# w_down's loads moved from SyncE's DMA queue to one that ScalarE issues

## The edit

SyncE no longer waits for the down product and no longer issues w_down's loads for experts 4 to 31; it issues gate and up alone. ScalarE issues them at the start of `collect`, right after its own wait for the down product of two experts earlier and before its two copies. Pack 0 is taken out of ScalarE's loop, since its first two `collect`s load nothing. Slots, semaphores and the counts waited for stay.

```diff
--- before.py
+++ after.py
@@ -511,8 +511,6 @@
                 for i, where in enumerate((first, second)):
                     sp.wait_ge(gu_done, 2 * pair + (i - 1))
                     load_gate_up(2 * pair + i, where)
-                    sp.wait_ge(down_done, 2 * pair + (i - 1))
-                    load_down(2 * pair + i, *where[2])
 
             with sp.Fori(2, OVER_AT // 2) as pair:
                 load_pair(pair)
@@ -793,22 +791,33 @@
                 act.wait_ge(gu_done, e + 1)
                 nc.scalar.activation(silu[:, i % 2, :], PS[:, B_GATE + i % 2, 0:P], ACT.Silu).then_inc(silu_ready, 1)
 
-            def collect(e, i):
+            def load_down(w, i):
+                s = (EVEN, ODD)[i % 2][2]
+                act.dma_start(slot[s], wd_d[bass.ds(w, 1)].rearrange("e p n -> p (e n)")).then_inc(loaded[s], 16)
+
+            def collect(e, i, load=True):
                 act.wait_ge(down_done, e + 1)
+                if load:
+                    load_down(e + 2, i)
                 for j in range(2):
                     ins = nc.scalar.activation(Y[SLOTS * i:SLOTS * (i + 1), D_STRIP * j:D_STRIP * (j + 1)],
                                                PS[SLOTS * j:SLOTS * (j + 1), B_DOWN + i % 2, 0:D_STRIP], ACT.Copy)
                 ins.then_inc(y_act, 1)
 
-            with act.Fori(0, PACKS - 1) as pack:
+            def expert_pack(pack):
                 e = PACK * pack
                 turn_combine(pack)
                 gate(e, 0)
                 gate(e + 1, 1)
                 for i in range(PACK):
-                    collect(e + i, i)
+                    collect(e + i, i, not isinstance(pack, int) or i >= 2)
                     if i + 2 < PACK:
                         gate(e + (i + 2), i + 2)
+
+            expert_pack(0)
+            with act.Fori(1, PACKS - 1) as pack:
+                expert_pack(pack)
+
             def split_half(n):
                 act.wait_ge(raw_loaded[n % RAW], 16 * (n // RAW + 1))
                 if n >= HI:
@@ -851,9 +860,9 @@
                         over_weights_turned(j)
                         over_gate(j)
                         over_collect(j)
-            collect(OVER_AT + 2, 2)
+            collect(OVER_AT + 2, 2, False)
             gate(OVER_AT + 3, 3)
-            collect(OVER_AT + 3, 3)
+            collect(OVER_AT + 3, 3, False)
 
             split_half(0)
             act.preload_act_table_set(SQRT_SET)
```

## What the kernel has to compute

```python
def hierarchical_moe(x, ...):
    ...  # routing: combine[n, g, e] holds a token's weight for each expert, zero for most
    out = jnp.zeros((n, D), dtype=x.dtype)
    for g in range(N_GROUPS):
        h = jax.nn.silu(jnp.einsum('nd,edf->nef', xt, w_gate[g])) * jnp.einsum('nd,edf->nef', xt, w_up[g])
        out = out + jnp.einsum('nef,efd->nd', h * combine[:, g, :, None], w_down[g])
    return out.reshape(B, S, D)
```

## The kernel as it stood

| | us |
|---|---|
| time, median of 3 runs | 1114.71 |
| the profiled execution's own time | 1114.88 |
| its span in the trace | 1113.1 |
| TensorE busy | 889.3 |
| VectorE busy | 530.1 |
| ScalarE busy | 360.0 |

### One profiled run, no edit

How to read it: one execution, slowest core, us unless ns; L and a number is a source line. 1 busy time by engine, 2 the same in 40 slices (tenths; PEclk the granted TensorE clock), 3 DMA queues, 4 the chain that set the end, 5 groups by cost and what they waited for, 6 DMA issues and landing times.

```text
span 1113.1 us, 17939 instructions
## 1 busy us (share of the span) xinstructions
PE 889.3 (80%) x7803; PEld 724.2 (65%) x7803; DVE 530.1 (48%) x832; ACT 360.0 (32%) x473; POOL 204.6 (18%) x90
## 2 busy tenths in 40 slices
PE   7987868656464747565687699998999989999997
PEld 6986865323242424233353599588899988988986
DVE  4553554202121212121222789999984756644542
ACT  5624212101010101010111544466466345524441
POOL 1041400000000000000000978404039920000000
PEclk9999869878797878787897699999999989999999
DMA  9860738999999999999999255234457544454520
GB/s 345 263 266 1 312 142 333 429 426 429 427 430 427 430 427 429 428 428 429 428 426 385 70 176 182 76 116 148 151 183 264 197 151 152 168 210 169 208 78 38
DMA packets 83794, 299.90 MB, mean 269 GB/s; under 512 B 9197, under 2 KB 47645, under 8 KB 71453
## 3 DMA queue, kind: packets, MB, share of 16 engines
q1 hardware_dynamic: 83021, 297.95, 68.1%
q0 software_dynamic: 576, 1.18, 0.4%
q10 hardware_dynamic: 144, 0.00, 0.0%
HBM read 298.07 MB, written 1.05 MB: 269 GB/s over the span
## 4 chain that ended last, share of the span: by engine, by line
PE 56%; DMA 29%; DVE 9%; ACT 3%; issue 2%; SPq 1%; DVEq 0%; ACTq 0%
DMA mem<-in_w_up 26%; PE PS L1693 12%; PE PS L1694 12%; PE PS L1695 12%; PE PS L1868 8%; PE PS L1877 3%; DVE PS L1494 2%; DMA mem<-in_w_in 2%; PE PS L2050 1%; PE PS L1856 1%; PE PS L2053 1%; DVE mem L1604 1%; DMA mem<-in_w 1%; PE PS L1890 1%; DVE ring_rest L1472 1%
## 5 line engine op out<-in xcount | busy, mean ns | idle before, releaser
L1868 PE MATMUL PS<-mem 128*32 128x256 f32 x2048 | 157.8, 476 | 127.2 <-DMA mem<-in_w_up 127.1
L1868 PEld LDWEIGHTS PS<-mem 128*32 128x32 f32 x2048 | 84.6, 136 | 202.2 <-issue 180.8
L1695 PE MATMUL PS<-HT_hi,ring_rest 128*128 128x256 f32 x752 | 214.2, 285 | 0.0
L1695 PEld LDWEIGHTS PS<-HT_hi,ring_rest 128*128 128x128 f32 x752 | 145.4, 193 | 0.0
L1693 PE MATMUL PS<-HT_hi,z_hi 128*128 128x256 f32 x440 | 126.8, 288 | 7.6 <-ACT mem L889 5.6
L1288 DVE TENSOR_TENSOR mem<-mem,PS 128x128 f32<-128x128 f32 x32 | 12.2, 380 | 253.3 <-ACT mem L794 253.3
L1694 PE MATMUL PS<-HT_rest,z_hi 128*128 128x256 f32 x440 | 126.1, 287 | 0.0
L622 POOL TENSOR_TENSOR ring_rest<-mem,z_hi 128x2048 fp32r<-128x2048 f32 x19 | 88.3, 4657 | 102.4 <-DVE ring_rest L1472 83.9
L1611 DVE TENSOR_TENSOR ring_rest<-mem,mlp_hi 128x4096 fp32r<-128x4096 f32 x16 | 70.8, 4424 | 57.9 <-ACT mlp_hi L988 57.9
L627 POOL TENSOR_TENSOR ring_rest<-mem,z_hi 128x512 fp32r<-128x512 f32 x4 | 5.9, 1518 | 479.6 <-ACT z_hi L816 479.6
L1693 PEld LDWEIGHTS PS<-HT_hi,z_hi 128*128 128x128 f32 x440 | 86.0, 196 | 9.0 <-ACT mem L889 8.1
(11 more groups left out here) (355 smaller groups left out, 1889.5 us busy)
## 6 DMA issues: line engine op xcount, KB each, us to landing
mem<-in_w_gate SPq DMA_DIRECT2D x32, 2048.0 KB, 15.6
mem<-in_w_up SPq DMA_DIRECT2D x32, 2048.0 KB, 20.2
mem<-in_w_down SPq DMA_DIRECT2D x32, 2048.0 KB, 12.4
mem<-in_w SPq DMA_DIRECT2D x16, 2048.0 KB, 8.1
mem<-in_w_in SPq DMA_DIRECT2D x30, 1024.0 KB, 5.3
mem<-in_w_in SPq DMA_DIRECT2D x4, 2048.0 KB, 18.1
mem<-in_w_b_out SPq DMA_DIRECT2D x4, 1536.0 KB, 8.8
mem<-in_w_out SPq DMA_DIRECT2D x2, 2048.0 KB, 15.8
```

Source lines behind the costliest of these rows:

```text
L1695: ins = nc.tensor.matmul(dst, s_rest, m_hi, start=False, stop=stop and n == len(terms) - 1, skip_group_check=True)
L1868: ins = nc.tensor.matmul(PS[SLOTS * j:SLOTS * (j + 1), bank, 0:2 * F_STRIP].rearrange("p (w n) -> p w n", w=2), xg[:, k, :], w[:, :, k, F_ ...
```

## Measured

The kernel now needs 0.69% more time.

The changed kernel took 1123.04 us (median of 5 runs, 1121.86 to 1129.9), the kernel before 1115.42 us on the same chip: a ratio of 1.0069 with a 95% interval of 1.0043 to 1.0096. It is 7.6 us slower.

A forecast was written before the change was run, and what follows sets the result against it. The DMA engines, full at 428 GB/s, were taken to bound the expert stage, unchanged at some 411 us; 1114.7 us plus 3.3 us of remaining shift gave 1118 us, range 1111 to 1124.

The forecast's parts named there:

- the likeliest case: Whole kernel: idle time at the expert stage's end takes up part of the shift, about 3 us remain, 1118 us; same, 0.53.
- removing SyncE's wait for the down product: Expert stage: SyncE's 293.0 us in 28 waits cost nothing, since enough loads were always queued behind them.
- the engines share evenly: Expert stage, two queues: about equal shares, so w_down arrives early and gate and up later by up to 4.9 us.
- the expert stage keeps its pace: Expert stage: DMA stays at 428 GB/s, so 28 experts at 14.7 us still take some 411 us.
- gate and up of expert 30 start 4 to 7 us later: End of expert stage: w_down of expert 30 is through before these loads, delaying matmuls that started at 583.07 us.
- the 5.24 us in which TensorE waits for nothing that the profile shows: After expert 30's gate and up, at the overfull tokens' products: idle time expected to take up part of the shift.
- the strongest way to the other side: End of expert stage: idle time stays whole, the whole 7 us comes through, 1122 us; slower had chance 0.35.
- expert 31's w_down takes its share too: End of expert stage, part of the 1122 us case: this load too takes bandwidth from gate and up.

## Review

### Why the prediction was right, and where a step failed

The direction of the mechanism was right, the size of the likeliest case was not: 1118 us was forecast, 1123.04 us measured, 1.0069 of before [1.0043, 1.0096], at the upper end of the range of 1111 to 1124 us. The main cause is the order in which the bytes arrive. The 16 DMA engines give the two queues about the same share, 50.7% and 48.7% of their time from 580 to 593.6 us, up to the moment when expert 30, the last but one, has its gate and up, so that w_down, which an expert needs last, takes bandwidth from gate and up, which are waited for. At the end of the stage no idle time takes this up. One load shows it: with w_down of expert 30 alone on ScalarE's queue and the other 31 as before, that expert's gate and up start 5.0 us later and the kernel takes 1.0033 of before [1.0011, 1.0054]; with the last four loads there it takes 1.0053 [1.0035, 1.0072].

TensorE's granted clock is not the cause. The time of a run goes with its mean granted clock, in 17 runs of the kernel before on one chip from 1111.42 us at 0.905 to 1120.06 us at 0.896, but at the same clock the difference stays: at 0.903 the kernel before took 1111.95 to 1114.4 us in four runs on that chip, the changed kernel 1121.56 us in one.

Point by point:

- That removing SyncE's wait for the down product is worth nothing held: SyncE waited 293.0 us for it before and 59.5 us for gate and up, waits 367.8 us for gate and up now, and the kernel is slower.
- That the engines share evenly held. The Trainium skill, "DMA: Bandwidth & Descriptors", section "Issuing engines are not separate DMA queues", states that DMAs started by the scalar, sync or gpsimd engine run on the same 16 engines and interleave, and that issuing from several engines saves only issue time. This case's trace agrees: 1.28 and 1.23 MB from 586 to 592 us on the two queues, and from 172 to 540 us, in stretches of 60 to 180 us, the two together moved 409 to 428 GB/s, where one queue had moved 420 to 428.
- That the expert stage keeps its pace, some 411 us, did not hold. From 172 to 360 us DMA fell to 409, 418 and 424 GB/s from 420, 428 and 428 (in 68, 60 and 60 us), which is 3.0 us beside the 0.7 us by which the stage began later. w_down, eagerly fetched, was through, one expert's gate and up were all that was left to move, and the DMA engines ran short before the next had begun. With the loads of experts 4 to 27 alone on ScalarE's queue the kernel took 1.0019 of before [0.9999, 1.0038] and expert 30's gate and up came 4.4 us late in its trace; the time alone does not settle that part.
- That gate and up of expert 30 start 4 to 7 us later was too low: 9.8 us in the one trace of the changed kernel and 8.2 us in the other. The 5.0 us of expert 30's own w_down and the 3.0 us of lost pace make 8.0 us; what the other 1.8 us of the first trace are stays open.
- That the 5.24 us in which TensorE waits for nothing that the profile shows would take up part of it is the step that failed, and it carried the likeliest case, which left 3.3 us of a shift of 4 to 7 us. They are not slack that ends at a fixed moment but follow the work before them: 4.9 to 5.7 us in all ten traces, wherever the products before them ended.
- What was given as the strongest way to the other side, the idle time staying whole and a shift of 7 us coming through at 1122 us, is nearest to what happened, in part by luck: the shift was larger, with 3.0 us of lost pace that this way did not have, and part of it was given back. One piece of it did not show: that expert 31's w_down takes its share too. Issued some 12 us later, after gate and up of expert 30 had been computed, that load left the time at 1.0074 [1.0051, 1.0098], against 1.0068 [1.0046, 1.0091] for the changed kernel on the same chip.

Part of the shift, 10.5 us in the span's own time, was given back: expert 31's gate and up ran 3.64 us instead of 4.92 us, at a granted clock of 1.00 (the 2.4 GHz level) from 611 to 615 us, where it was 0.59 from 600 to 604 us before, most of it at the 1.2 GHz level; TensorE had stood idle for 5 us shortly ahead of both. This part is not shown to come from the change: in the run with expert 31's load issued later the same products took 4.82 us. A little more came back later, and 7.9 us are left at the end of the span. That SyncE issues gate and up without waiting for the down products is not the cost but a gain within the change: with its old waits restored and w_down left on ScalarE's queue, the kernel took 1138.01 us.

### What to carry to other kernels

Here the DMA engines were full at 428 GB/s, and a second queue added no bandwidth; it replaced the order that one queue kept for free. Before a load is moved to another queue in such a stage, ask which load it will now overtake, whether somebody waits for that one, and what the first queue still has to do once the eager loads are through. Idle time that the profile puts down to nothing is slack only if something shows that it ends at a fixed moment.

### What the runs showed of the hardware that was not expected

- A queue of bulk loads can run short although its issuer issues as soon as a slot is free: from 286 to 292 us of the changed kernel the only queue that moved weights took 86.6% of the engines' time and moved 1.90 MB, 317 GB/s, while the next load was issued at 287.79 us, 0.2 us after the matmuls that freed its slot. In the same stretch of the kernel before it was 101.3% and 2.59 MB.
- With two queues the moment of issue matters in both directions. w_down of experts 4 to 27 issued after the expert's own gate and up, and not after the down product two experts earlier, came too late: 74.0 us of waits for it from 240 to 540 us and 1148.45 us in all.
- With the first pack taken out of ScalarE's loop, 13 of the 14 activation table loads in the expert stage, 1283 ns each, are gone, and ScalarE's busy time fell from 360.0 to 343.2 us. This does not come from where w_down is issued: it is so too with only expert 30's w_down moved (343.1 us). The table loads lay in the time in which ScalarE waits for TensorE, and from 240 to 540 us that kernel's DMA moves the same 428 GB/s as the kernel before.
- The changed kernel's second set of six runs spread from 1118.1 to 1125.13 us; the shortest of them, of which its second trace is, has the highest mean granted clock, 0.906, where the others have 0.895 to 0.904. What sets that clock no run here tells.
- The 5 us in which TensorE waits for nothing that the profile shows, before expert 30's down product, stand where the program skips a conditional block for further overfull experts. In each of the ten traces one packet of 16 KB on the DMA queue named instruction passes in this time, and it ends 1.5 to 1.6 us before TensorE goes on: in the kernel before from 594.65 to 595.75 us, with TensorE idle from 592.05 to 597.29 us. That TensorE waits there for its code, behind full DMA engines, fits this; no run tried it. DMA view of before, 592.1 to 597.2 us:

```profile
q1 hardware_dynamic: 146, 2.13, 98.6%
q8 instruction: 1, 0.02, 1.4%
```
